# First layer: half-array attention products in six visits instead of nine, and one stick pair's weights in the residual's buffer

**Profiler page.** One profiled execution on the slowest core, in us unless ns is written; L12 is line 12 of the kernel. 1 busy time (PEld: TensorE's weight loads), 2 busy tenths in 40 slices (PEclk: granted clock), 3 DMA queues, 4 the chain that ended last, 5 costly groups with the idle time before them and its releaser, 6 DMA issues.

```text
span 598.2 us, 9656 instructions
## 1 busy us (share of the span) xinstructions
PE 590.4 (99%) x3387; PEld 508.1 (85%) x3387; DVE 422.7 (71%) x694; ACT 342.9 (57%) x644; POOL 27.3 (5%) x49
## 2 busy tenths in 40 slices
PE   9999999999999999999999999999999999999995
PEld 7988887888888888888888898888888888888885
DVE  4699868877776556655887878768677666665637
ACT  5777977466555544554556667636566455555430
POOL 1011111100000000000010000002000000000000
PEclk9999999999999999999999999999999999999999
DMA  8757427376765565564447543662767655555401
GB/s 312 264 178 263 141 70 250 104 253 215 233 219 187 196 204 180 182 205 140 146 139 273 184 141 112 210 202 77 236 217 239 213 189 170 181 188 192 140 1 70
DMA packets 30112, 109.43 MB, mean 183 GB/s; under 512 B 3376, under 2 KB 3376, under 8 KB 29952
## 3 DMA queue, kind: packets, MB, share of 16 engines
q1 hardware_dynamic: 28512, 102.77, 52.2%
q0 software_dynamic: 1568, 6.23, 3.1%
HBM read 107.94 MB, written 1.05 MB: 182 GB/s over the span
## 4 chain that ended last, share of the span: by engine, by line
PE 95%; DMA 2%; DVE 1%; ACT 1%; DVEq 0%; issue 0%; POOL 0%; ACTq 0%; POOLq 0%
PE bank L1212 27%; PE bank L1120 24%; PE bank L1126 13%; PE bank L1647 4%; PE bank L1476 3%; PE bank L1113 2%; PE bank L1190 2%; PE bank L1641 2%; PE bank L1651 2%; DMA raw<-stream_in 2%; PE bank L1166 2%; PE bank L1165 2%; PE bank L1172 2%; PE bank L1307 1%; PE bank L1318 1%; PE bank L1298 1%
## 5 line engine op out<-in xcount | busy, mean ns | idle before, releaser
L737 DVE TENSOR_TENSOR wlo<-raw,whi 128x1024 fp32r<-128x1024 f32 x190 | 225.0, 1223 | 44.0 <-ACT whi L367 43.7
L367 ACT CAST whi<-raw 128x1024 fp32r<-128x1024 f32 x190 | 191.0, 1047 | 16.6 <-DMA raw<-stream_in 15.6
L1120 PE MATMUL bank<-hTs,whi 128*128 128x512 f32 x640 | 152.2, 390 | 0.0
L1120 PEld LDWEIGHTS bank<-hTs,whi 128*128 128x128 f32 x640 | 118.8, 188 | 23.7
L1212 PE MATMUL bank<-whi,oThi 128*128 128x512 f32 x234 | 92.2, 394 | 0.0
L1212 PE MATMUL bank<-whi,oTlo 128*128 128x512 f32 x234 | 91.3, 390 | 0.0
L1212 PE MATMUL bank<-wlo,oThi 128*128 128x512 f32 x234 | 91.1, 389 | 0.0
L1126 PEld LDWEIGHTS bank<-hTs,wlo 128*128 128x128 f32 x640 | 81.9, 191 | 3.0
L1126 PE MATMUL bank<-hTs,wlo 128*128 128x256 f32 x640 | 83.2, 283 | 0.0
L1212 PEld LDWEIGHTS bank<-whi,oThi 128*128 128x128 f32 x234 | 44.0, 188 | 9.3 <-issue 1.0
L1212 PEld LDWEIGHTS bank<-wlo,oThi 128*128 128x128 f32 x234 | 43.9, 188 | 9.4
(11 more groups left out here) (192 smaller groups left out, 719.1 us busy)
## 6 DMA issues: line engine op xcount, KB each, us to landing
raw<-stream_in SPq DMA_DIRECT2D x190, 512.0 KB, 5.1
qT<-ln_rows_in POOLq DMA_DIRECT2D x8, 512.0 KB, 5.2
kT<-stream_in SPq DMA_DIRECT2D x2, 512.0 KB, 5.4
v<-xT_in SPq DMA_DIRECT2D x2, 512.0 KB, 5.4
h<-x_in POOLq DMA_DIRECT2D x1, 1024.0 KB, 7.2
out<-h SPq DMA_DIRECT2D x4, 256.0 KB, 2.1
dist<-consts_in POOLq DMA_DIRECT2D x1, 384.0 KB, 3.8
ukv<-w_uk_in POOLq DMA_DIRECT2D x1, 256.0 KB, 7.0
```

Source lines behind the costliest of these rows:

```text
L367: nc.scalar.copy(whi[:, c % RING, j * HW:(j + 1) * HW], raw[:, c % RAW, j * HW:(j + 1) * HW]).then_inc(whi_ready, 1)
L737: nc.vector.tensor_tensor(wlo[:, c % RING, cols], raw[:, c % RAW, cols], whi[:, c % RING, cols].bitcast(F32), ALU.subtract).then_inc(wlo_r ...
L1120: mm(dst[:], whi[:, slot, off + k * P:off + (k + 1) * P], hTs[:, k].rearrange("p j s -> p (j s)"), start=(k == 0), stop=False)
```

**Starting point.**

- time, median of 3 runs: 600.74 us (600.45 to 601.2)
- profiled execution: time / span: 599.96 us / 598.2 us
- TensorE matmul busy: 590.4 us (99%)
- TensorE weight loads busy: 508.1 us (85%)
- VectorE busy: 422.7 us (71%)
- ScalarE busy: 342.9 us (57%)
- GpSimd busy: 27.3 us (5%)
- read from memory: 107.94 MB, 182 GB/s over the span
- mean granted clock of TensorE: 0.999

**Reference program.**

```python
q_a, c_kv, q_idx, k_idx, w_idx, q_b, k_b, v_b = jnp.split(x @ w_in, cuts, axis=-1)
o_a = dsa_attention(q_a, rms_norm(c_kv, kv_norm), q_idx, k_idx, w_idx * IDX_HEADS ** -0.5, w_uk, w_uv)
o_b = stick_breaking_attention(q_b, k_b, v_b)
return jnp.concatenate([o_a, o_b], axis=-1) @ w_out
# o_a, 8 heads: softmax over 64 selected keys, p @ values of a shared latent
# o_b, 8 heads: z = q.k / 8; a = exp(log_sigmoid(z) + sum over later keys j of log_sigmoid(-z_j)), strictly causal; a @ v
# behind it, in each layer: h = LN(ALPHA*h + mixer), then h = LN(ALPHA*h + swiglu(h))
```

**Modification.** Value products and scores of several pairs are put into the same slot, so that half-array products stand in slots 0, 5, 8, 11, 12 and 15 instead of 0, 5, 8, 10, 11, 12, 13, 15 and 16. The stick weights of the third pair (m = 2) go to `stick_side`, a part of `h`'s buffer, instead of the shared `stick`; the residual is loaded into `h` behind the value products of that pair instead of early. The last two A pairs are evacuated by one instruction of each engine. ScalarE's and VectorE's order from slot 12 on is written out. The fourth A pair's transposes come ahead of slot 15's first half. The arithmetic is the same.

```diff
...
         ukv = sb("ukv", [P, 2, 4, P])
-        stick = ukv[:].rearrange("p t a b -> p t (a b)")[:, :, 0:TRI]
         kvrow = sb("kvrow", [P, P])
...
         early = h[:].rearrange("p t d -> p (t d)")
+        stick_main = ukv[:].rearrange("p t a b -> p t (a b)")[:, :, 0:TRI]
+        stick_side = early[:, 0:2 * TRI].rearrange("p (e c) -> p e c", e=2)
         qiT = early[:, 0:2 * S].rearrange("p (k s) -> p k s", s=S)
...
         FILL0 = [(4 + s // 2, s % 2) for s in range(12)] + [(10, 0), (11, 0), (10, 1), (11, 1), (12, 0), (12, 1)]
-        Z_AT, R_AT, BV_AT = {0: 0, 5: 1, 8: 2, 11: 3}, {3: 0, 7: 1, 10: 2, 13: 3}, {5: 0, 10: 1, 12: 2, 15: 3}
-        S_AT, T_AT, AV_AT = {5: 0, 8: 1, 11: 2, 13: 3}, {8: 0, 11: 1, 13: 2, 15: 3}, {10: 0, 12: 1, 15: 2, 16: 3}
+        Z_AT, R_AT, BV_AT = {0: 0, 5: 1, 8: 2, 11: 3}, {3: 0, 7: 1, 10: 2, 13: 3}, {5: 0, 11: 1, 12: 2, 15: 3}
+        S_AT, T_AT, AV_AT = {5: 0, 8: 1, 11: 2, 12: 3}, {8: 0, 10: 1, 13: 2, 15: 3}, {11: 0, 12: 1, 15: 2}
         EARLY = (0, 5, 11)
-        BOTH_AT = (10, 12)
+        BOTH_AT = (11, 12)
...
                     PV[kind, at[s]] = len(PV)
+        PV["A", 3] = len(PV)
         for j in range(C_PAIRS):
...
+        def stick(m, e):
+            return (stick_side if m == 2 else stick_main)[:, e, :]
...
                     zero_future(scratch[:, 2 + e % 2, :], sp_ready, e + 1, sp_masked)
-                if m == 0:
+                if m == 3:
...
                     pool.wait_ge(vA_done, 1)
+                    pool.wait_ge(pv_done, PV["B", 2] + 1)
                     pool.dma_start(h[:], x).then_inc(x_loaded, 16)
                 for e in (2 * m, 2 * m + 1):
-                    zero_future(stick[:, e % 2, :], a_exp, e + 1, a_masked)
+                    zero_future(stick(m, e % 2), a_exp, e + 1, a_masked)
...
                     act.wait_ge(rem_done, n + 1)
-                    if n >= 2:
-                        act.wait_ge(pv_done, PV["B", m - 1] + 1)
-                    nc.scalar.activation(stick[:, n % 2, :], bank[n % 2][:, 0:TRI], ACT.Exp).then_inc(a_exp, 1)
+                    if m in (1, 3):
+                        act.wait_ge(pv_done, PV["B", m // 2] + 1)
+                    nc.scalar.activation(stick(m, n % 2), bank[n % 2][:, 0:TRI], ACT.Exp).then_inc(a_exp, 1)
...
                     evac_oT_hi("B", BV_AT[s])
-                if s in AV_AT and s not in BOTH_AT:
-                    evac_oT_hi("A", AV_AT[s])
-            for s in range(SLOTS0):
+            def evac_last_hi():
+                act.wait_ge(pv_done, PV["A", 3] + 1)
+                nc.scalar.copy(oThi[:, 2:4, :], bank[3][:].rearrange("p (k s) -> p k s", k=2)).then_inc(oThi_ready, 2)
+            for s in range(12):
                 if s == 2:
...
                     evac_l0_low(*FILL0[s - 1])
-                if s == 12:
-                    act.wait_ge(proj_evac, 9)
-                    evac_proj(9, 9, v[:, :, S:2 * S])
-                if s == 12:
-                    exp_rows(2 * S_AT[s - 1])
-                    values_hi(s)
-                    stick_hi(Z_AT[s - 1])
-                    exp_rows(2 * S_AT[s - 1] + 1)
-                    fill_split_hi(12, 1)
-                elif s - 1 in EARLY and s - 1 in S_AT:
+                if s - 1 in EARLY and s - 1 in S_AT:
                     dsa_exp(S_AT[s - 1])
-                if s not in EARLY and s < 17:
+                if s not in EARLY:
                     fill_split_hi(7 + s // 2, s % 2)
-                if s == 16:
-                    fill_split_hi(15, 1)
                 if s in T_AT:
...
                     evac_probT(2 * T_AT[s] + 1)
-                if s in R_AT and s not in BOTH_AT:
+                if s in R_AT:
                     stick_exp(R_AT[s])
-                if s != 12:
-                    values_hi(s)
-                if s in R_AT and s in BOTH_AT:
-                    stick_exp(R_AT[s])
+                values_hi(s)
                 if s in Z_AT:
...
+            act.wait_ge(proj_evac, 9)
+            evac_proj(9, 9, v[:, :, S:2 * S])
+            exp_rows(4)
+            values_hi(12)
+            stick_hi(3)
+            exp_rows(5)
+            fill_split_hi(12, 1)
+            fill_split_hi(13, 0)
+            evac_probT(4)
+            evac_probT(5)
+            exp_rows(6)
+            exp_rows(7)
+            stick_exp(3)
+            fill_split_hi(13, 1)
+            fill_split_hi(14, 0)
+            evac_probT(6)
+            evac_probT(7)
+            values_hi(15)
+            fill_split_hi(14, 1)
+            evac_last_hi()
+            fill_split_hi(15, 0)
+            fill_split_hi(15, 1)
...
                     evac_oT_lo("B", BV_AT[s])
-                if s in AV_AT and s not in BOTH_AT:
-                    evac_oT_lo("A", AV_AT[s])
+            def evac_last_lo():
+                dve.wait_ge(oThi_ready, PV["A", 3] + 1)
+                nc.vector.tensor_tensor(oTlo[:, 2:4, :], bank[3][:].rearrange("p (k s) -> p k s", k=2),
+                                        oThi[:, 2:4, :].bitcast(F32), ALU.subtract).then_inc(oTlo_ready, 2)
...
-            for s in range(SLOTS0):
+            def dsa_logits(j):
+                for n in (2 * j, 2 * j + 1):
+                    logits(n, 2.0 ** (-8.0 * (n + 1) / A_HEADS), dsel[:])
+            for s in range(12):
                 if s == 2 or s == 3:
...
                     add_l0(*FILL0[s - 1])
-                if s == 12:
-                    values_lo(s)
                 if s - 1 in Z_AT:
...
                     normalise(S_AT[s - 1])
-                if s == 12:
-                    split_lo_half(12, 1)
-                if s and s not in EARLY and s < 17:
+                if s and s not in EARLY:
                     split_lo_half(7 + s // 2, s % 2)
-                if s == 16:
-                    split_lo_half(15, 1)
-                if s != 12:
-                    values_lo(s)
+                values_lo(s)
                 if s in S_AT:
-                    for n in (2 * S_AT[s], 2 * S_AT[s] + 1):
-                        logits(n, 2.0 ** (-8.0 * (n + 1) / A_HEADS), dsel[:])
+                    dsa_logits(S_AT[s])
                 if s in Z_AT:
...
+            values_lo(12)
+            stick_lo(3)
+            normalise(2)
+            dsa_logits(3)
+            split_lo_half(12, 1)
+            normalise(3)
+            split_lo_half(13, 0)
+            split_lo_half(13, 1)
+            split_lo_half(14, 0)
+            values_lo(15)
+            split_lo_half(14, 1)
+            evac_last_lo()
+            split_lo_half(15, 0)
+            split_lo_half(15, 1)
...
                 elif n < A_HEADS - 2:
-                    pe.wait_ge(oTlo_ready, n)
+                    pe.wait_ge(oTlo_ready, (1, 1, 5)[n // 2])
                 for b in range(3):
...
                     if m < 3:
-                        pe.wait_ge(probT_ready, 2 * m)
+                        pe.wait_ge(probT_ready, 4)
                 else:
                     pe.wait_ge(kA_ready, 2)
-                value_pair("B", m, m * P, (stick[:, 0], stick[:, 1]))
+                value_pair("B", m, m * P, (stick(m, 0), stick(m, 1)))
...
                     pe.wait_ge(oTlo_ready, PV["A", j] - 1)
-                elif j == 2:
+                else:
                     pe.wait_ge(logits_done, A_HEADS)
-                else:
-                    pe.wait_ge(oTlo_ready, PV["A", 3])
                 value_pair("A", j, 512 + j * P, (probT[:, 2 * j % 4], probT[:, (2 * j + 1) % 4]))
...
+            def transpose_pair(j):
+                transpose_probs(2 * j)
+                transpose_probs(2 * j + 1)
...
-                if s in T_AT:
-                    transpose_probs(2 * T_AT[s])
-                    transpose_probs(2 * T_AT[s] + 1)
-                if s in R_AT and s not in BOTH_AT:
+                if s in R_AT:
                     stick_rest(R_AT[s])
+                if s in T_AT and s != 15:
+                    transpose_pair(T_AT[s])
                 if s in BV_AT:
...
                     dsa_values(AV_AT[s])
-                if s in R_AT and s in BOTH_AT:
-                    stick_rest(R_AT[s])
+                if s == 15:
+                    dsa_values(3)
                 if s in Z_AT:
...
                     visit_l0(s)
+                if s == 15:
+                    transpose_pair(3)
                 fill_l0(*FILL0[s], 0, js=(0,) if s == 12 else (0, 1))
...
```

**Outcome.** About level: a run takes 0.17% more time than it did.

The change made the kernel slower: 601.35 us median (600.74 to 601.9, 22 runs) against 600.6 us of the kernel before, measured beside it; the ratio is 1.0017, with a 95% interval of 1.0011 to 1.0023, which is about 1.0 us.

What follows compares the result with a forecast made beforehand. TensorE's own work was taken to set the pace from about 43 to 105 us, with most of the gain lost at the first normalisation: 0.4 of 0.9 us put through, 600.74 - 0.4 = 600.3 us, range 599.3 to 601.6.

Steps and rivals of the forecast that it cites:

- Three visits fewer are worth 0.9 us: First layer's attention: gathering half-array products saves 0.30 us a visit, 0.9 us for three visits fewer.
- one way in and one way out: TensorE's price of each visit to half-array products: 0.15 us going in and 0.15 coming out, 0.30 together.
- Up to 105 us TensorE alone sets the pace, and everything that the products need comes in time: First layer's attention, about 43 to 105 us: TensorE busy without a gap; weights, probabilities and residual should come in time.
- The gain must pass the first normalisation, and VectorE starts it about as before: First normalisation, entered at 106.70 us before: VectorE starts about as before, TensorE waits, 0.4 of the 0.9 us gets through.
- The strongest way to the other side: First normalisation: bunched loads bring the chunk and VectorE's start 1.5 us later, 602.0 us; slower by over 0.2% given 0.15.

**Why the prediction was wrong.**

**The main cause.** The three visits fewer save most of what they were meant to save (0.74 us), and the change loses more than that in two waits of TensorE. At the first normalisation TensorE waits 1.23 us (0.37 and 0.86) for rows that VectorE normalises late, held up by weight chunks that land late. At 61 us it waits 0.50 us in a chain that begins with GpSimd's second mask standing behind a weight split of VectorE; the kernel before meets that order in a part of its executions only, the changed kernel, by its times, in all of them. With both repaired (chunk 13 split early again and the normalisation's rows loaded early; the split at 58 us made to wait for the masks) the changed kernel took 599.33 us against 601.35 as it was made, and 0.9982 (0.9973 to 0.9991) of the kernel before.

**The forecast was 600.3 us, the measured time 601.35, and the kernel went the other way.** The time lies inside the stated range (599.3 to 601.6), which had room for either sign; that is no credit to the mechanism.

- *Three visits fewer are worth 0.9 us.* Right in kind, a little too large: from the start of slot 10 to the last output product the new order took 39.05 us against 39.79, so 0.74 us. The runs agree: on one chip, the kernel before with the mask put first took 600.12 us, the changed one with all repairs 599.33, which is 0.79 us less. The forecast took each visit for one way in and one way out. But in two of the gathered visits (slots 11 and 12) scores now stand right behind values, and they take the same time there as behind full-array products (0.63 us), so that change from one half-array form to the other is not saved: from slot 10 on there are 8 changes of form instead of 12, four fewer and not six.
- *Up to 105 us TensorE alone sets the pace, and everything that the products need comes in time.* This step failed, in a place that was not looked at. The residual's load was judged by its use only, not by what its absence does where it used to be. In the trace of the kernel before ScalarE waited 0.66 us for a weight chunk at 47 us (0.50 to 0.66 in the four traces with the load in that place, nothing in the seven without), and a mask on GpSimd began at 48.56 us, 0.03 us ahead of VectorE's split, which took 1.21 us. With the load gone from there ScalarE did not wait, the mask was 0.11 us ahead, and the split took 1.37 us. Ten microseconds on, VectorE came out of its sums with the next split's input already there, so the split began before the second mask, and the two masks took 1.82 instead of 0.87 us. From TensorE's products of 43 us to slot 10 it took 30.39 us where it had been 29.52, 0.87 us more.
- *What that order costs.* The kernel before's times fall into two bands, 41 of 75 runs about 599.94 us and 34 about 600.84, 0.90 us apart. With the residual's late load alone it took 600.85 us, with all its runs at or near the upper band; with the split made to wait for the masks, it lost the upper band (all its runs at 599.7 to 600.44) and the changed one fell by 0.68 us. The stretch from 43 us to slot 10 tells the same in all eleven traces: 30.37 to 30.42 us in the seven with the split ahead of the second mask, 29.64 or 29.65 in the three with the wait added, 29.52 in the kernel before. That the mask's place decides between the bands is shown by that wait; that the residual's load acts through the order at 48 us is read from the traces and not tested by itself. The early load makes the good order possible, not certain: in the other three traces with it ScalarE waited 0.50 to 0.60 us at 47 us, the mask was 0.07 to 0.10 us ahead, the split took 1.38 to 1.40 us, and the bad order followed in the two that had no wait added.
- *The gain must pass the first normalisation, and VectorE starts it about as before.* The place was right, the size wrong, and with it the sign. VectorE started at 108.71 instead of 106.70 us; 1.05 us of that it brought along (by so much slot 10 begins later), 0.96 us is its own. The forecast saw that the splits of chunk 13 go behind the fourth pair's normalisation, and called the raw buffers free at about the same time as before or later. In the trace the first half of chunk 13 was split at 96.79 instead of about 90.6 us, the load into its place went out at 98.18 us and took 5.68, and the next loads bunched: ScalarE waited 4.0 us for landed chunks between 84 and 120 us, where the kernel before waited 0.4. The normalisation's rows were issued 3.1 us later as well (96.58 instead of 93.50 us), as GpSimd issues them behind the last masks, which came later; the DMA engines were fully busy from 100 to 106 us. Splitting both halves early took the kernel to 600.72 us, 0.63 less, but with the chunks still landing late and the entry at 108.31 (0.82 us of that is the mask's, not yet repaired there: slot 10 began at 73.65 us, with all repairs at 72.83); loading the rows early alone gave 601.22, hardly anything. With both, and the mask put first, it took 599.33, 1.34 us less than with the mask put first alone (600.67). So the late splits and the rows together carry this loss. How it divides between them is not shown: no run has the splits early and the mask first with the rows late. Two traces speak for the rows: with the splits early and the rows late, the first half of chunk 16 was issued at 98.61 us and rounded by ScalarE at 106.08, behind a wait of 1.65; with the rows early too it was issued at 97.79 and rounded without a wait, from about 103.2 on.
- *The strongest way to the other side: the chunk 1.5 us later, 602.0 us.* That was the way it went, and it was given a small chance. No sum stands behind its 602.0 us: 600.74 less the 0.9 saved and with 1.5 added would have been 601.3.

The sum as measured: 0.74 us saved; 1.44 us lost from the last output product ahead of the first turning of normalised rows to the end of the last turning (9.52 us instead of 8.08, 1.23 of it the two waits); and about 0.5 us because by its times every execution now has the split ahead of the second mask (0.90 us between the bands, times the 41 of 75 in the lower one). Together that is 1.2 us slower, where 1.0 was timed. The two traces alone give 1.05 - 0.74 + 1.44 = 1.75 us, against 1.7 between their spans.

One thing stays open. With only the first half of chunk 13 split earlier the kernel took 602.21 us, up to 604.09. The loads of the second half still went out late, but why this was slower than not moving anything isn't shown.

**What to carry to other kernels.**

Where transfers wait for buffers to come free, an instruction put ahead of the one that frees a buffer is paid for a ring's length later: look for the place where the freed buffer's next content is needed, and put the freeing instruction into idle time ahead (here VectorE stood idle for 1.62 us right ahead of the fourth pair's normalisation). Doing it by half is no half gain: with one of the two freeing splits put there the kernel took 602.21 us, with both 600.72. A load that moves leaves a gap that is also an event: whoever waited behind it now comes sooner, and small races on other engines may be decided the other way. And when the times of a kernel fall into two bands, look for an order that differs from execution to execution; one wait that fixes it may be worth half of what the change in hand saves (it took the mean of the kernel before from 600.50 to 600.10 us).

**What the runs showed of the hardware.**

GpSimd's masks and VectorE's splits hold each other up. Two masks of 128x256 take 0.87 us undisturbed and 1.82 us with a split of 128x1024 in the way; the split takes 1.21 to 1.23 us alone and 1.37 to 1.46 with a mask ahead of it. No wait is printed for this, since no semaphore is involved: only the longer durations tell. The second mask, held up by the split that ran from 58.64 to 59.87 us, ended at 60.1. The Trainium skill, page "SBUF — State Buffer", section "SBUF: two separate sides", says that GpSimd and VectorE share a pair of SBUF ports as an exclusive lock, which a VectorE instruction with two SBUF inputs also takes against a GpSimd one that reads SBUF, and that the one that starts first holds it for the whole instruction. With that the trace agrees.

Going into half-array products costs TensorE about 0.15 us and coming out as much (0.58 against 0.43 us, 0.55 against 0.40), and score products take 0.63 us right behind value products as behind full-array ones. With four changes of form fewer 0.74 us were saved, an estimated 0.19 each. The Trainium skill, page "TensorEngine Tiling (Array Packing)", section "Key Properties", says that a change of tiling mode drains the engine. With that this case's rows agree.
